# The convolution module's normalisation on ScalarE, two blocks ahead

**Trace summary.** The page is one execution under the profiler, slowest core; times in us unless marked ns, Lnnn a source line. Parts: engine busy times, 40 slices in busy tenths (PEclk is TensorE's granted clock), DMA queues, the critical chain, the costliest instruction groups (busy, mean ns, idle before and its releaser), DMA issues.

```text
span 3558.8 us, 58301 instructions; the slowest of 8 cores (3512.0 to 3558.8 us)
## 1 busy us (share of the span) xinstructions
PE 2859.4 (80%) x18255; PEld 1565.0 (44%) x18556; DVE 1706.4 (48%) x2822; ACT 1623.4 (46%) x3068; POOL 895.3 (25%) x1030
## 2 busy tenths in 40 slices
PE   1999864984899968888859997659858999688886
PEld 0444553432444445555524445534324444455554
DVE  0444464521344436666634443745323444577775
ACT  1444342302344327777744443422023444588886
POOL 0000340351222212333320002503512221233333
PEclk9999977996999989999979998879979999899999
DMA  9532373596223254343644323636952321533231
GB/s 185 118 83 72 99 160 75 154 264 185 93 86 113 83 124 133 98 140 99 157 113 103 83 72 92 168 81 162 273 165 107 113 76 73 162 99 116 95 103 53
DMA packets 208311, 429.81 MB, mean 121 GB/s; under 512 B 56592, under 2 KB 106896, under 8 KB 204688
## 3 DMA queue, kind: packets, MB, share of 16 engines
q1 hardware_dynamic: 153328, 289.48, 27.1%
q0 software_dynamic: 54688, 136.59, 16.4%
HBM read 353.90 MB, written 131.07 MB: 136 GB/s over the span
## 4 chain that ended last, share of the span: by engine, by line
PE 59%; DMA 11%; DVE 9%; issue 8%; SPq 7%; ACT 4%; POOL 1%; DVEq 0%; ACTq 0%; POOLq 0%; another core or an unknown queue 0%
PE ps L475 26%; PE ps L483 8%; PE ps L1742 7%; DMA arena<-wmod 4%; SPq L1254 3%; PE ps L1693 3%; SPq L1243 3%; PE ps L1682 2%; DMA xres<-arena 2%; PE ps L820 2%; PE ps L436 2%; ACT arena L1785 2%; DVE arena L1893 1%; PE ps L1663 1%; DMA arena<-xres 1%
## 5 line engine op out<-in xcount | busy, mean ns | idle before, releaser
L475 PE MATMUL ps<-arena 128*128 128x512 bf16 (+1 forms) x4732 | 1022.8, 371 | 16.7 <-DVE arena L462 9.2
L475 PEld LDWEIGHTS ps<-arena 128*128 128x128 bf16 x4832 | 468.8, 98 | 516.5 <-issue 32.3
L1893 DVE TENSOR_REDUCE arena<-ps 128x1 f32<-128x642 f32 (+2 forms) x528 | 423.0, 804 | 335.9 <-PE ps L1673 333.6
L1785 ACT ACTIVATE arena<-ps,arena 128x642 bf16<-128x642 f32 (+2 forms) x528 | 414.9, 786 | 223.7 <-DVE arena L1893 161.6
L483 PE MATMUL ps<-arena 128*128 128x512 bf16 x1528 | 355.3, 382 | 21.8 <-DMA arena<-win 18.0
L1794 ACT COPY arena<-ps 128x640 bf16<-128x640 bf16 (+2 forms) x528 | 355.4, 674 | 3.9 <-PE ps L1682 3.9
L401 ACT ACTIVATE arena<-arena 128x1024 bf16<-128x1024 f32 x136 | 142.9, 1050 | 412.0 <-DMA arena<-xres 392.9
L1742 PE MATMUL ps<-arena 128*128 128x512 bf16 x993 | 249.9, 384 | 63.1 <-DVE arena L1883 53.6
L1139 PE MATMUL ps<-arena 128*128 128x512 bf16 x1066 | 247.0, 392 | 30.1 <-DVE arena L1207 29.1
L647 DVE SCALAR_TENSOR_TENSOR arena<-arena,ps 128x512 bf16<-128x512 f32 x64 | 154.2, 2410 | 235.6 <-PE ps L483 214.8
L1944 POOL TENSOR_TENSOR arena<-identb_s,arena 128x512 bf16<-128x512 bf16 x132 | 136.9, 1037 | 485.3 <-DVE arena L1848 485.3
(11 more groups left out here) (159 smaller groups left out, 4040.6 us busy)
## 6 DMA issues: line engine op xcount, KB each, us to landing
arena<-xres SPq DMA_DIRECT2D x32, 2048.0 KB, 12.1
xres<-arena SPq DMA_DIRECT2D x256, 128.0 KB, 4.3
arena<-wmod POOLq DMA_DIRECT2D x12, 2048.0 KB, 23.3
arena<-win POOLq DMA_DIRECT2D x10, 2048.0 KB, 28.0
arena<-xres SPq DMA_DIRECT2D x34, 512.0 KB, 8.9
arena<-x SPq DMA_DIRECT2D x32, 512.0 KB, 11.2
sA<-arena POOLq DMA_DIRECT2D x32, 512.0 KB, 4.5
sB<-arena POOLq DMA_DIRECT2D x32, 512.0 KB, 4.1
```

The lines of the kernel that those rows point to most:

```text
L475: mm = pe.matmul(p[:, :nt], Win[:, c, m * 128:(m + 1) * 128], h[:, c, :nt], start=c == 0, stop=c == KC - 1)
L1785: act.activation(b["p"][s % 3][:, :g.n], PS[:, g.s0:g.s0 + g.n], AF.Exp, bias=sq[:, 0, g.hh:g.hh + 1], scale=1.0, accum_out=sq[:, 1, g.hh: ...
L1893: dve.reduce_max(b["SQ"][g.q % 2][:, 0, g.hh:g.hh + 1], PS[:, g.s0:g.s0 + g.n], AX.X, negate=True).then_inc(*max_set.up(l, s))
```

**Timings so far.**

| what | before |
|---|---|
| time, median of 3 runs (lowest to highest) | 3716.8 us (3574.86 to 3873.67) |
| profiled execution: its time | 3560.31 us |
| its span on the slowest core | 3558.8 us |
| span of the eight cores | 3512.0 to 3558.8 us |
| busy: TensorE matmul, VectorE, ScalarE, GpSimd | 80%, 48%, 46%, 25% |
| in 512 to 590 us: TensorE busy, VectorE, ScalarE, GpSimd | 40.90, 46.75, 19.32, 9.67 of 78.00 us |
| same stretch: granted TensorE clock | 0.76 |

**Reference program.**

```python
u = a_val * jax.nn.sigmoid(a_glu)
u = jax.nn.silu(_layernorm(_dwconv(u, a_conv_w) + a_conv_b, a_ln_g, a_ln_b))
y_a = (u @ a_pw_w + a_pw_b) * jax.nn.silu(a_gate)

def _layernorm(x, g, b):
    mu = jnp.mean(xf, axis=-1, keepdims=True)
    var = jnp.mean(jnp.square(xf - mu), axis=-1, keepdims=True)
    y = (xf - mu) * lax.rsqrt(var + EPS)
    return y * g + b
```

**Patch.** The normalisation leaves VectorE's list. GpSimd now also writes `nm` = -mean and `nb` = -mean * `lr`, and ScalarE computes `z` = `lr` * x + `nb` as an activation with scale and bias. ScalarE's list becomes: normalisation of blocks 0 and 1, then SiLU of block j and normalisation of block j+2 in turn.

```diff
-        for k, s in (("st", 24), ("mv", 8), ("sd", 4), ("lr", 4)):
+        for k, s in (("st", 24), ("mv", 8), ("sd", 4), ("lr", 4), ("nm", 4), ("nb", 4)):
             b[k] = [A.alloc([128, s], F32) for _ in range(3)]
...
     def act_even_conv(l, b, n, nxt):
...
+        def norm(j):
+
+            act.wait_ge(*lr_set.at(l, j))
+            if j == 0:
+                act.wait_ge(*mod_mm.at(nxt, 2))
+            if j >= 2:
+                act.wait_ge(*zt_mm.at(l, j - 2, 1))
+            for i in range(ntile(j)):
+                src = b["CT"][:, 4 * j + i, :] if blocks[j][0] == 0 else b["CTc"][:, i, :]
+                ins = act.activation(b["z"][j % 2][:, i, :], src, AF.Identity, bias=b["nb"][j % 3][:, i:i + 1],
+                                     scale=b["lr"][j % 3][:, i:i + 1])
+            ins.then_inc(*z_set.up(l, j))
+
+        norm(0)
+        norm(1)
         for j in range(NB):
             silus(j)
+            if j + 2 < NB:
+                norm(j + 2)
...
     def dve_even_conv(l, b, n, nxt):
...
-        def norm(j):
-            mv = b["mv"][j % 3].rearrange("p (i s) -> p i s", s=2)
-            dve.wait_ge(*lr_set.at(l, j))
-            if j == 0:
-                dve.wait_ge(*mod_mm.at(nxt, 2))
-            if j >= 2:
-                dve.wait_ge(*zt_mm.at(l, j - 2, 1))
-            for i in range(ntile(j)):
-                ins = dve.tensor_scalar(b["z"][j % 2][:, i, :], src(j, i), mv[:, i, 0:1], b["lr"][j % 3][:, i:i + 1],
-                                        ALU.subtract, ALU.mult)
-            ins.then_inc(*z_set.up(l, j))
...
         stats(0)
         stats(1)
-        norm(0)
         for j in range(NB):
             if j + 2 < NB:
                 stats(j + 2)
-            if j + 1 < NB:
-                norm(j + 1)
             gated(j)
...
     def pool_even_conv(l, b, n, nxt):
...
-            sd = b["sd"][j % 3][:, :n_]
-            pool.tensor_scalar(sd, b["mv"][j % 3].rearrange("p (i s) -> p i s", s=2)[:, :n_, 1], EPS, None, ALU.add, ALU.bypass
-                               ).then_inc(*sd_set.up(l, j))
+            sd, nm, lr = (b[k][j % 3][:, :n_] for k in ("sd", "nm", "lr"))
+            mv = b["mv"][j % 3].rearrange("p (i s) -> p i s", s=2)
+            pool.tensor_scalar(nm, mv[:, :n_, 0], -1.0, None, ALU.mult, ALU.bypass)
+            pool.tensor_scalar(sd, mv[:, :n_, 1], EPS, None, ALU.add, ALU.bypass).then_inc(*sd_set.up(l, j))
             pool.wait_ge(*sd_set.at(l, j))
-            pool.tensor_tensor(b["lr"][j % 3][:, :n_], sd, negh[:, :n_], ALU.pow).then_inc(*lr_set.up(l, j))
+            pool.tensor_tensor(lr, sd, negh[:, :n_], ALU.pow).then_inc(*lr_set.up(l, j, "root"))
+            pool.wait_ge(*lr_set.at(l, j, "root"))
+            pool.tensor_tensor(b["nb"][j % 3][:, :n_], nm, lr, ALU.mult).then_inc(*lr_set.up(l, j))
```

More of the change, by code:

```diff
@@ L840, in pe_even_conv, with act_even_conv @@
         end(pe, "pe", n)
-    def act_even_conv(l, b, n):
+    def act_even_conv(l, b, n, nxt):
         begin(act, n)
@@ L2090, in act_program @@
             elif kind == "even_conv":
-                act_even_conv(l, b, n)
+                act_even_conv(l, b, n, nxt)
             elif kind == "even_out":
```

**Forecast.** The prediction took a ring of waits over two blocks, 18.1 us, as the bound: 9 a block against 12.2, seven blocks at 3.2 us, 22 a layer, 45 in all below the median before, so 3670 us, range 3500 to 3730.

**After the run.** The edit saved 1.4% of the run time.

The changed kernel takes 3521.68 us (median of 4 runs, 3519.36 to 3522.17). Its ratio to the kernel before is 0.9861, 95% interval 0.9838 to 0.9885: 1.4% less, about 50 us of the 3570 us that the kernel before takes undisturbed. Two of the four times of the kernel before, 3716.80 and 3873.67 us, lie over 4% above its fastest, 3566.64 us, and are left out of that ratio.

A forecast was written before the change was run, and what follows sets the result against it.

The forecast's parts named there:

- the ring: In the nine blocks' stretch after the change: waits across VectorE, GpSimd, ScalarE and TensorE spanning two blocks, 18.1 us, 9 a block.
- the sum: Gate tail 0.8, statistics 2.9, GpSimd 2.7, normalisation 2.3, SiLU 2.8, half the transposes 1.0, pointwise product up to 5.6: 18.1 us.
- The likeliest case, within 2%: Whole kernel's time within 2% of before: chance 0.76, against 0.18 for faster and 0.06 for slower by over 2%.
- the seven blocks counted: Of a layer's nine blocks, first and last gain little; the other seven gain 3.2 us each, 22 us a layer.
- 45 below the median before: Whole kernel: the 45 us gained in two layers, taken from the median time before, give 3670 us.
- The range: Whole kernel's time between 3500 and 3730 us, because the three runs before lie 300 us apart.
- ScalarE's four copies: Normalisation of one block on ScalarE: four instructions of about 0.55 us each, 2.3 us beside SiLU's 2.8.
- gate tail and pointwise product: VectorE's end of the gate product, 0.8 us, and TensorE's product after the transposes, up to 5.6 us.
- GpSimd's two small operations: Work added to GpSimd for each block, writing `nm` and `nb`: estimated at 0.8 us together.
- The strongest way to the other side: GpSimd's chain and ScalarE's normalisation each take twice the count: 23 us over two blocks, no gain, kernel about 3730 us.

**Why the prediction was right on the ring and wrong on the time.**

**The main cause.** The gain comes from the order of VectorE's list, not from the work that left it. The nine blocks, from the first statistics to the last gate product, are called the stretch here; it occurs in layers 0 and 2. Before, a block's normalisation (1.9 us) stood behind the statistics of a later block (2.9 us), these behind a gate product, and TensorE's transposes waited for all of them: 12.2 us a block. With the normalisation merely put ahead of those statistics, still on VectorE, the stretch took 74.5 us in layer 0 instead of 100.3, and the kernel 0.9851 of the time before (0.9835 to 0.9867). The change itself, which reaches the same by way of ScalarE, took 77.2 us and 0.9861 (0.9838 to 0.9885). With the normalisation's work put back on VectorE beside the change, as a copy that nobody reads, the stretch stayed at 77.3 us in layer 0 and rose by 3.5 us in layer 2 on the slowest core, and by 1.1 and 2.8 us on the mean of eight cores: the relief is worth that much of some 23 us. TensorE's matmuls also took less time with the lines exchanged (45.8 us busy in the stretch instead of 53.3), at a higher granted clock (0.86 instead of 0.78); no run separates that from the shorter waits.

**The ring after the change: right.** The prediction named a new ring, a chain of waits that closes on itself over two blocks: ScalarE's SiLU of one block stands behind a normalisation that waits for GpSimd's factors (`lr` and `nb`), these wait for statistics, and the statistics for an earlier gate product. The trace shows it at 17.24 us; the sum had 18.1. With VectorE's statistics three blocks ahead of the gate product instead of two, the factors were ready in time, and the stretch of layer 0 went from 77.2 to 58.3 us with no engine's work changed (ratio 0.9755, 0.9733 to 0.9776), so the ring did hold it.

**The gain: right.** The prediction said 22 us a layer and 45 in all, 1.2%. The stretches show 23.1 and 22.1, together 45.2; the ratio says 1.4%, 1.2 to 1.6. The likeliest case, within 2%, came. Part of the agreement is luck: the ring came out 3.6 us a block shorter than the 12.2 before, not 3.2, which over the seven blocks counted would be 25 us a layer, so that count was too high.

**The time: wrong.** The step that failed is the last one, "45 below the median before": it took 45 us from 3716.8, a median of three times that lay 300 us apart. The profiled execution before took 3560.31 us and the lowest of the three times was 3574.86. 45 less than these is 3515 to 3530 us, and 3521.68 was measured. The kernel before takes about 3570 us undisturbed, so the base was 146 us too high; 3670 us was 148 too high, all but 2 of it from the base. The range, which held the time, spent most of its width on that spread. The page's own time should have been the base, since the rows were read from that execution.

**Terms of the sum that were mis-sized.** ScalarE's four copies were put at 2.3 us, by halving a square of twice the columns (1050 ns); they take 2.94, 806 ns for a single one, since part of an instruction's time does not halve with its columns, and this one reads scale and bias from tiles, which the square does not. The Trainium skill says so in "ScalarE: Activation LUTs", section "What ACT_TABLE_LOAD costs": 186 ns and 0.833 ns a column, and about 93 ns for each pointer operand. By it an estimate for 512 columns with scale and bias from pointers is 799 ns; the trace agrees (median 803 ns). The other way, gate tail and pointwise product were put at 6.4 us; in the ring they take 5.3 (536.11 to 541.37 us): the sum took the longest product seen before, 5.61 us, and this one takes 4.49, while the tail behind it is 0.77 for the 0.8 counted. GpSimd's two small operations were put at 0.8 us, an estimate without a row of its own, and take 0.43 (0.23 and 0.20). The errors nearly cancelled.

**The strongest way to the other side** was that GpSimd's chain and ScalarE's copies each take twice what was counted, which makes the ring 23 us. GpSimd's chain took 2.5 us against 2.7, the copies 2.9 against 2.3. It did not come near.

**What to carry to other kernels.**

When several steps of one engine lie in a ring with other engines, look first at their order: whatever stands ahead of the step that others wait for lengthens the ring, and two exchanged lines gave here all that moving the work to another engine did. The Trainium skill, "Perfetto Trace Analysis", section "Identifying the Most-Contended Engine", tells to optimise the engine of highest occupancy first; in this stretch that rule points at VectorE (64.6 us busy in 100.3, TensorE 53.3), and the runs show that VectorE's load was not the limit: with the order changed and the load kept, it was 63.9 us busy in 74.5. A load becomes a limit once the ring is open: with the normalisation on ScalarE and the statistics a block earlier the stretch took 58.3 us, less than those 63.9. When a step moves to another engine, ask which later work of that engine it blocks while it waits, and produce its inputs one block earlier if it does. And subtract a gain from the execution that the rows were read from.

**What the runs showed of the hardware.**

The same pointwise product of 16 matmuls took 3.62 to 5.61 us, by the clock that TensorE was granted during it. In the kernel before, the product at 529.18 us, whose transposes stood behind 5.78 us of idle, took 5.61 us at a granted clock of 0.64. In the changed kernel the product at 536.11 us, behind 6.26 us of idle, took 4.49 us at 0.80; the next one, with no idle ahead, 3.62 us at 1.00, the level of 2.4 GHz. The length of the wait alone does not settle it: with VectorE's two lines exchanged, products whose transposes stood behind 2.93 us of idle took 3.62 us at 1.00 (542.60) or 5.30 us at 0.68 (533.47). Time and clock multiply to 3.6 us each time.

With the statistics a block earlier, the clock granted in the middle of the blocks was 1.00, against 0.79 in the middle (524 to 572 us) of the changed kernel, and each product there took 3.62 us. Shorter waits thus went with shorter matmuls: TensorE's busy time in the stretch fell from 53.31 us before to 46.58 with the change and 42.34 with the earlier statistics, for the same matmuls (283 to 287 records of them). The mean clock of the whole stretch, 0.78, 0.78 and 0.88, also counts time without matmuls (0.50, the level of 1.2 GHz, at 506 to 507 us of the kernel before), and does not show the first of the two steps.

GpSimd's power over 128x4 numbers took 1.05 us in the kernel before while VectorE took statistics (at 505.97 us), and 1.17 to 1.18 us while VectorE normalised (at 508.93 and 526.13 us). In the changed kernel, where VectorE does not normalise, it took 1.04 to 1.05.
